# Each feed-forward layer with its norms as one program

### What is the reference?

```python
def rms_norm(x, g):
    xf = x.astype(jnp.float32)
    y = xf * lax.rsqrt(jnp.mean(xf * xf, axis=-1, keepdims=True) + RMS_EPS)
    return (y * g.astype(jnp.float32)).astype(x.dtype)

def conv_ffn(x, w_up, conv_w, conv_b, w_down):      # w_up 1024 x 5632, w_down 2816 x 1024
    h = x @ w_up
    h = depthwise causal convolution of width 3 along the sequence + conv_b
    a, u = jnp.split(h, 2, axis=-1)
    return (jax.nn.gelu(a, approximate=True) * u) @ w_down

for l in range(2):
    h = rms_norm(x, norm_g[l, 0])
    h = rwkv7_time_mix(h, ...) if l == 0 else swa_sink_attention(h, k_sh, v_sh, ...)
    x = x + rms_norm(h, norm_g[l, 1])
    h = conv_ffn(rms_norm(x, norm_g[l, 2]), w_up[l], conv_w[l], conv_b[l], w_down[l])
    x = x + rms_norm(h, norm_g[l, 3])
```

### What does the change do?

Norms, both ways up and both ways down of a layer become one program without a barrier inside. The norm ahead is made for each half by itself: the first half's at the start, the second half's during the first half's way down. The norm behind the first half and its residual (now all on GpSimd) are spread over the steps of the second half's way up. Sums of squares are taken as columns (one matmul of one column for 128 tokens and 128 features), the root is a power on GpSimd, and TensorE spreads it over the partitions into PSUM. PSUM holds three steps of the way up, as two banks serve the norms. Weights of the way down are asked for in steps 30 and 34 of the way up, those of the second way up during the first way down; six steps are asked for ahead where five were. The gelu is done in place. The part of the convolution that reaches into the half before is one add for each step, where it was two operations, with the products made once between the halves.

```diff
 def ffn(k, l):
+
     d = k.d
-    prenorm(k, 4 * l + 2, OFF_W, 1 if l == 0 else 2)
...
+    k.wreset(OFF_H)
...
+    h = A(8 * 1024, BF16).rearrange("p (c t) -> p c t", c=8)
+    G = A(22 * 1024, BF16).rearrange("p (k t) -> p k t", k=22)
...
+    NW, PF = 8, 6
+    wup = [A(8 * 128, BF16).rearrange("p (k f) -> p k f", k=8) for _ in range(NW)]
+    o = A(8 * 1024, F32).rearrange("p (c t) -> p c t", c=8)
+    e4 = A(4, F32)
+    rs = A(8, F32).rearrange("p (g t) -> p g t", g=2)
+    OFF_C = k.wtop
+    cv = [A(1024, F32) for _ in range(4)]
+    k.wreset(OFF_C)
+    sq = [A(8 * 512, BF16).rearrange("p (c t) -> p c t", c=8) for _ in range(2)]
+    cw = lambda kk, ch, n=1: k.par[:, 176 + (l * 3 + kk) * 44 + ch: 176 + (l * 3 + kk) * 44 + ch + n]
...
-    for hf in range(2):
-        k.wreset(TOP)
-        ffn_up(k, l, hf, G, halo, wdn, cw, cb)
-        k.wreset(TOP)
-        ffn_down(k, l, hf, G, wdn)
-
...
+    pair = lambda n: k.ps[:, (n % 3) * 1024:(n % 3 + 1) * 1024]
...
-        for n in range(PF):
-            load(n)
-        for n in range(44):
-            if n + PF < 44:
-                load(n + PF)
-            if n % 2 == 1:
-                i = n // 2
-                w.wait_ge(a_ge, inst * 22 + i + 1)
-                w.wait_ge(v_cv, inst * 44 + n + 1)
-                e.tensor_tensor(G[:, i, :], ga[i % 2], cv[n % 4], ALU.mult).then_inc(g_G, 1)
-        e.dma_start(out=wdn[0], in_=d["w_down"][l, 0, :, :, :]).then_inc(d_wdn[0], 16)
-        w.wait_ge(g_G, inst * 22 + 22)
...
     def pe(e, w):
-        for n in range(44):
-            N = inst * 44 + n
+        def up(hf, n):
+            N = base(hf) + n
             w.wait_ge(d_wup[N % NW], 16 * (N // NW + 1))
-            if N >= 4:
-                w.wait_ge(v_cv, N - 3)
+            w.wait_ge(v_nm, NM0 + 8 * (norm(PRE[hf], 1) + 1))
+            if n < 3:
+                w.wait_ge(v_do, 2 * down(hf, 0))
+                w.wait_ge(v_cv, base(hf))
+            else:
+                w.wait_ge(v_cv, N - 2)
             for g in range(2):
-                tg = hf * 2 + g
                 for kk in range(8):
-                    ins = e.matmul(k.bank((n % 4) * 2 + g), wup[N % NW][:, kk, :], hT[:, kk, 1 + tg * 512: 1 + (tg + 1) * 512],
-                                   start=kk == 0, stop=kk == 7)
+                    ins = e.matmul(k.bank((n % 3) * 2 + g), wup[N % NW][:, kk, :], h[:, kk, gs[g]], start=kk == 0, stop=kk == 7)
             ins.then_inc(p_up, 1)
 
+        def down_block(hf, oc, g, lo=0, hi=22):
+            m = down(hf, oc)
+            q = 2 * m + g
+            w.wait_ge(d_wdn[m % 2], 16 * (m // 2 + 1))
+            if lo == 0:
+                w.wait_ge(v_cv, base(hf) + 42 + min(oc, 2))
+                if 2 * oc + g >= 6:
+                    w.wait_ge(v_do, q - 5)
+            for kk in range(lo, hi):
+                w.wait_ge(g_G, 22 * (2 * l + hf) + kk + 1)
+                ins = e.matmul(k.bank((2 * oc + g + 4) % 6), wdn[m % 2][:, kk, :], G[:, kk, gs[g]], start=kk == 0, stop=kk == 21)
+            if hi == 22:
+                ins.then_inc(p_dn, 1)
+
+        def stat(stage, g):
+            Q = norm(stage, g)
+            if stage < 2:
+                w.wait_ge(a_ns, 8 * (4 * l + 2 * stage + g + 1))
+            else:
+                w.wait_ge(a_os, 16 * (2 * l + stage - 2) + 15 + g)
+            w.wait_ge(v_ne, Q)
+            for tb in range(4):
+                for c in range(8):
+                    ins = e.matmul(k.bank(6, tb, tb + 1), sq[g][:, c, tb * 128:(tb + 1) * 128], k.onesb[:, 0:1], start=c == 0, stop=c == 7)
+            ins.then_inc(p_ns, 1)
+
+        def spread(stage, g):
+            Q = norm(stage, g)
+            w.wait_ge(g_np, Q + 1)
+            w.wait_ge(v_nm, NM0 + 8 * Q)
+            for tb in range(4):
+                ins = e.matmul(k.bank(7, tb * 128, (tb + 1) * 128), rs[:, g, tb:tb + 1].to_broadcast([128, 128]), k.ident, start=True, stop=True)
+            ins.then_inc(p_nb, 1)
+
+        stat(0, 0)
+        stat(0, 1)
+        spread(0, 0)
+        spread(0, 1)
+        for hf in range(2):
+            for n in range(44):
+                up(hf, n)
+                if hf == 1 and n == 0: stat(2, 1)
+                if hf == 1 and n == 2: spread(2, 0)
+                if hf == 1 and n == 15: spread(2, 1)
+            for oc in range(8):
+                if oc == 0:
+                    down_block(hf, 0, 0, 0, 19)
+                    down_block(hf, 0, 1, 0, 19)
+                    down_block(hf, 0, 0, 19, 22)
+                    down_block(hf, 0, 1, 19, 22)
+                else:
+                    down_block(hf, oc, 0)
+                    down_block(hf, oc, 1)
+                if hf == 0 and oc == 0: stat(1, 0)
+                if hf == 0 and oc == 0: stat(1, 1)
+                if hf == 0 and oc == 1: spread(1, 0)
+                if hf == 0 and oc == 3: spread(1, 1)
+            stat(2 + hf, 0)
+            if hf == 1: stat(3, 1)
+        spread(3, 0)
+        spread(3, 1)
+
     def act(e, w):
-        for n in range(44):
-            N, i, ch = inst * 44 + n, n // 2, chan(n)
-            if n % 2 == 1:
-                w.wait_ge(g_G, inst * 22 + i - 1)
-            else:
-                w.wait_ge(a_ge, inst * 22 + i - 1)
+        def squares(stage, g):
+            Q = norm(stage, g)
+            w.wait_ge(p_ns, Q - 1)
+            if stage == 1:
+                w.wait_ge(g_G, 22 * (2 * l) + 22)
+                w.wait_ge(v_cv, base(0) + 44)
+            for c in range(8):
+                e.activation(sq[g][:, c, :], xs(c, stage, g), AF.Square).then_inc(a_ns, 1)
+
+        def out_square(hf, oc, g):
+            q = 2 * down(hf, oc) + g
+            w.wait_ge(v_do, q + 1)
+            if oc == 0:
+                w.wait_ge(p_ns, norm(1 + hf, g) + 1 if hf == 0 else norm(2, g) + 1)
+                w.wait_ge(g_G, 22 * (2 * l + hf) + 22)
+                w.wait_ge(v_cv, base(hf) + 44)
+            e.activation(sq[g][:, oc, :], o[:, oc, gs[g]], AF.Square).then_inc(a_os, 1)
+
...
+            N, ch = base(hf) + n, chan(n)
+            i = N // 2
             w.wait_ge(p_up, N + 1)
-            e.activation(cv[n % 4], banks(n), AF.Identity, bias=cb(ch), scale=cw(2, ch)).then_inc(a_cv, 1)
-            if n % 2 == 1:
-                w.wait_ge(v_cv, N)
...
-                e.activation(ga[i % 2], cv[(n - 1) % 4], AF.Gelu_apprx_tanh).then_inc(a_ge, 1)
+            w.wait_ge(g_G, i - 1)
+            if n < 4:
+                stage = 2 * hf
+                w.wait_ge(p_ns, norm(stage, 0) + 1 if n < 2 else norm(stage, 1) + 1)
+            e.activation(cv[n % 4], pair(n), AF.Identity, bias=cb(ch), scale=cw(2, ch)).then_inc(a_cv, 1)
+
+        def gate(hf, n):
+            w.wait_ge(v_cv, base(hf) + n)
+            e.activation(cv[(n - 1) % 4], cv[(n - 1) % 4], AF.Gelu_apprx_tanh).then_inc(a_ge, 1)
+
+        squares(0, 0)
+        squares(0, 1)
+        for hf in range(2):
+            for n in range(44):
+                conv(hf, n)
+                if n % 2 == 1:
+                    gate(hf, n)
+            if hf == 0:
+                squares(1, 0)
+                squares(1, 1)
+            for oc in range(8):
+                for g in range(2):
+                    out_square(hf, oc, g)
...
     def dve(e, w):
-        for n in range(44):
-            N, ch, C, ps = inst * 44 + n, chan(n), cv[n % 4], banks(n)
+        def taps(hf, n):
+            N, ch, C, ps = base(hf) + n, chan(n), cv[n % 4], pair(n)
             w.wait_ge(a_cv, N + 1)
...
             if hf == 0:
-                e.tensor_copy(halo[:, ch, :], ps[:, 1022:1024]).then_inc(v_cv, 1)
+                e.tensor_copy(halo[:, :, ch], ps[:, 1022:1024]).then_inc(v_cv, 1)
             else:
...
-                e.scalar_tensor_tensor(C[:, 0:2], halo[:, ch, :], cw(0, ch), C[:, 0:2], ALU.mult, ALU.add).then_inc(v_c3, 1)
-                w.wait_ge(v_c3, m + 1)
-                e.scalar_tensor_tensor(C[:, 0:1], halo[:, ch, 1:2], cw(1, ch), C[:, 0:1], ALU.mult, ALU.add).then_inc(v_cv, 1)
-        w.wait_ge(v_cv, inst * 44 + 44)
...
+                w.wait_ge(v_c2, l * 44 + n + 1)
+                e.tensor_tensor(C[:, 0:2], C[:, 0:2], hz[:, :, ch], ALU.add).then_inc(v_cv, 1)
+
...
+        def mean(stage, g):
+            Q = norm(stage, g)
+            w.wait_ge(p_ns, Q + 1)
+            w.wait_ge(g_np, Q)
+            e.tensor_scalar(e4, k.bank(6, 0, 4), 1.0 / D, 1e-6, ALU.mult, ALU.add).then_inc(v_ne, 1)
+
+        def normed(hf, g):
+            Q = norm(hf, g)
+            w.wait_ge(p_nb, Q + 1)
+            if hf == 1:
+                w.wait_ge(p_up, base(1))
+            for c in range(8):
+                e.scalar_tensor_tensor(h[:, c, gs[g]], xs(c, hf, g), k.pcol(4 * l + 2, c), k.bank(7), ALU.mult, ALU.mult).then_inc(v_nm, 1)
+
+        def down_out(hf, oc, g):
+            q = 2 * down(hf, oc) + g
+            w.wait_ge(p_dn, q + 1)
+            w.wait_ge(g_dx, 16 * (2 * l + hf))
```

(150 more changed lines are left out.)

79 lines of the change are left out of this document (1 added, 78 removed).

### What did one profiled run look like?

One profiled execution on the slowest core, in us unless ns is written; L12 is line 12 of the kernel. 1 busy time (PEld: TensorE's weight loads), 2 busy tenths in 40 slices (PEclk: granted clock), 3 DMA queues, 4 the chain that ended last, 5 costly groups with the idle time before them and its releaser, 6 DMA issues. The chain is left out here.

```text
span 2886.8 us, 66779 instructions; the slowest of 8 cores (2862.6 to 2886.8 us)
## 1 busy us (share of the span) xinstructions
PE 2181.0 (76%) x26240; PEld 1166.2 (40%) x26240; DVE 1615.5 (56%) x2267; ACT 1188.1 (41%) x1936; POOL 1085.4 (38%) x1053
## 2 busy tenths in 40 slices
PE   2378888888888364697949792889987399749974
PEld 0155655556555221243424341445544144314432
DVE  5355666666554166775178615456654577147825
ACT  2155665666555122343124311466654344104510
POOL 0345666666665233243054304011121144144413
PEclk7699999999999577798979896789977599879987
DMA  5321222221121240353324335111000144334432
GB/s 173 53 39 36 56 42 42 56 42 35 36 42 22 57 154 0 48 77 57 61 43 78 61 61 67 30 31 16 16 15 1 25 67 70 61 86 76 77 60 79
DMA packets 84532, 154.97 MB, mean 54 GB/s; under 512 B 33760, under 2 KB 35040, under 8 KB 82688
## 3 DMA queue, kind: packets, MB, share of 16 engines
q0 software_dynamic: 52480, 109.86, 23.3%
q1 hardware_dynamic: 31744, 40.84, 4.3%
HBM read 244.77 MB, written 15.73 MB: 90 GB/s over the span
## 5 line engine op out<-in xcount | busy, mean ns | idle before, releaser
L1227 PE MATMUL pp<-arena 128*128 128x512 bf16 x2816 | 618.6, 382 | 127.0 <-DMA arena<-w_up 127.0
L1227 PEld LDWEIGHTS pp<-arena 128*128 128x128 bf16 x2816 | 275.1, 98 | 470.1 <-issue 140.6
L1305 PE MATMUL pp<-arena 128*128 128x512 bf16 x1408 | 318.4, 387 | 62.1 <-PEq L97 62.1
L1214 POOL TENSOR_TENSOR arena<-arena 128x1024 bf16<-128x1024 f32 x88 | 207.4, 2357 | 360.5 <-DVE arena L1260 180.5
L1239 ACT ACTIVATE arena<-pp,par_sb 128x1024 f32<-128x1024 f32 x176 | 211.9, 1204 | 288.8 <-PE pp L1227 284.2
L1249 DVE SCALAR_TENSOR_TENSOR arena<-pp,par_sb,arena 128x1023 f32<-128x1023 f32 x176 | 225.6, 1282 | 126.7 <-ACT arena L1239 117.5
L1251 DVE SCALAR_TENSOR_TENSOR arena<-pp,par_sb,arena 128x1022 f32<-128x1022 f32 x176 | 225.5, 1281 | 18.4
L1305 PEld LDWEIGHTS pp<-arena 128*128 128x128 bf16 x1408 | 139.9, 100 | 236.8 <-issue 77.2
L798 ACT ACTIVATE arena<-pp 128x1536 bf16<-128x1536 f32 (+1 forms) x160 | 204.8, 1280 | 69.0 <-PE pp L622 56.3
L1328 DVE COPY arena<-pp 128x512 f32<-128x512 f32 x64 | 44.3, 692 | 328.2 <-PE pp L1305 328.2
L488 PE MATMUL pp<-arena 128*128 128x512 bf16 x768 | 201.1, 407 | 31.2 <-DVE arena L860 20.9
(11 more groups left out here) (225 smaller groups left out, 4704.6 us busy)
## 6 DMA issues: line engine op xcount, KB each, us to landing
arena<-w_up POOLq DMA_DIRECT2D x176, 256.0 KB, 4.5
arena<-w_rkv POOLq DMA_DIRECT2D x32, 768.0 KB, 7.2
arena<-w_down POOLq DMA_DIRECT2D x32, 704.0 KB, 6.3
arena<-x SPq DMA_DIRECT2D x8, 2048.0 KB, 22.5
arena<-w_q POOLq DMA_DIRECT2D x32, 256.0 KB, 4.4
y<-arena SPq DMA_DIRECT2D x32, 256.0 KB, 2.1
arena<-zs SPq DMA_DIRECT2D x4, 1024.0 KB, 25.4
hs<-arena SPq DMA_DIRECT2D x3, 1026.0 KB, 5.8
```

What stands on the lines that cost most here:

```text
L1214: e.tensor_tensor(G[:, i, :], ga[i % 2], cv[n % 4], ALU.mult).then_inc(g_G, 1)
L1227: ins = e.matmul(k.bank((n % 4) * 2 + g), wup[N % NW][:, kk, :], hT[:, kk, 1 + tg * 512: 1 + (tg + 1) * 512], start=kk == 0, stop=kk == 7)
L1305: ins = e.matmul(k.bank((oc % 2) * 2 + g), wdn[oc % 2][:, kk, :], G[:, kk, g * 512:(g + 1) * 512], start=kk == 0, stop=kk == 21)
```

### What were the times without the change?

| what | value |
|---|---|
| time, median of 3 runs | 2942.86 us (2895.64 to 3053.51) |
| the profiled execution | 2888.31 us, span of its slowest core 2886.8 us |
| spans of the 8 cores | 2862.6 to 2886.8 us |
| busy TensorE / VectorE / ScalarE / GpSimd | 76% / 56% / 41% / 38% |
| TensorE's mean granted clock | 0.866 |
| granted clock, way up of the first half, layer 0 | 1.00 |
| granted clock, way down of that half | 0.97 |
| granted clock, way up of the second half | 0.98 |

### Faster or slower?

The changed kernel takes 0.93 of the time before, with an interval of 0.9234 to 0.9366. The profiled executions stand at 2694.3 us and 2888.3 us, 194 us apart. In several timed runs of both kernels one half of the chip's cores was held at a lower clock, so the medians of all runs, 2820.99 us (2694.31 to 2926.94, 4 runs) against 2919.25 us, say little of the change, and the ratio leaves those runs out. 0.93 of the 2888.3 us, and the 2694.3 us of the profiled execution, lie in the predicted range of 2665 to 2785 us; the median of all four does not.

The account below looks back on a forecast made before the run. TensorE bounds the feed-forward stages; 30 + 37.5 + 21 + 9 - 8, some 90 to 100 us a layer, twice, takes 190 from the profiled 2888, near 2700. With timed runs up to 165 us higher: 2710 us, range 2665 to 2785.

Parts of the forecast that it names:

- The pauses between way up and way down: In both halves of each layer: TensorE's 15.1 and 15.9 us standing still go to nearly nothing, 30 us saved.
- Between the halves: Between the two halves of each layer: TensorE's gap of 39.2 us shrinks to about 1.5 us, 37.5 us saved.
- The head: Before each layer's first matmul up: about 48 us of norm becomes two norms, together near 27 us, 21 us saved.
- The tail: End of each layer, 34 us: still waits for sixteen GpSimd residual adds behind 5 us of statistics, 25.5 us, 9 us saved.
- What was to be given back: In first way down and second way up: waiting for squares, new statistics and spreads, VectorE stall; net loss near 8 us per layer.
- The way to a slower time: Over the layers' matmuls: 530 us without a pause lowers mean clock to about 0.75, adding some 310 us; chance of slower 0.02.

### Why was the prediction right, and where two of its terms were wrong?

**The main cause.** The change saves 194 us (2888.3 to 2694.3 us in the profiled executions, ratio 0.93) because TensorE, which bounds the feed-forward layers, no longer stands still between their stages: in each layer 15.1 and 15.9 us between way up and way down, 38.3 of 39.2 us between the halves, and 21.8 of the 47.9 us ahead of the first matmul are gone. These are 91 of the 98 us that the first of the two layers lost; the second lost 101. With the norm behind the first half, the residual and the norm ahead of the second half all run in turn between the halves (the kernel before had the first two there), and all else as changed, the kernel took 2764.2 us, and the gap between the halves was 50.4 us. With the way-down weights alone asked for late again it took 2741.6 us, and TensorE waited 13.2 to 13.8 us for them four times. The share of the head, 21.8 us a layer, is read from the traces alone.

**The pauses between way up and way down, right.** The prediction took both to nearly nothing, 30 us a layer; 31.0 us went. Two things are needed together, weights asked for ahead and no program boundary: in the old structure, with its boundary, the same early request took only 4.2 to 4.5 us from each pause and left 0.9937 of the time, and without the boundary but with the weights asked for late 13.2 to 13.8 us of each pause stay. That 38 matmuls run before the last three products are needed matters little: in plain order TensorE waits 2.3 to 2.8 us, and the kernel took 2695.0 us.

**Between the halves, right.** 37.5 us were predicted, 38.3 us went. 4.8 of the old 39.2 us were a barrier and the way of the first weights up, behind the last multiply-add (1477.0 to 1481.7 in the trace); the prediction did not name them, but its sum took the whole gap.

**The head, right.** Two norms of 512 tokens ahead of the first matmul where there were four, about 27 us predicted and 26.1 us measured from the table load. Here too 4.8 of the 21.8 us saved are the barrier and the weights' way ahead of the first matmul, and not norms.

**The tail, wrong.** The step was that sixteen residual adds on GpSimd at 1.26 us end the layer 25.5 us behind the last matmul, 9 us sooner. The adds did end there, 25.3 us behind it. But the next program starts another 8.9 us later, where the old layer's end had cost about 0.4 us behind VectorE's last operation, so 0.7 us was saved. The missing term is the time GpSimd needs from its last operation to the boundary. With the last eight adds on VectorE, GpSimd was done 15.7 us and not 25.4 behind the start of the first statistics at the end, its next instruction followed 9.3 us behind it again, and the kernel took 2672.3 us. With GpSimd's wait for its own last add taken away the distance stayed at 9.2 us. What it is made of is open: at the end of the old ways down the same distance is 2.0 us, at the end of attention 3.8, and neither the draining of GpSimd nor the way to the next code was tried by itself.

**What was to be given back, wrong in size and in sign.** The prediction took 8 us a layer off: 6.8 us of waiting for the squares in the first way down, new statistics and spreads at 6 us against 3.5 us of old statistics, and a stall of 2 us in the second way up. (The 8 us come out if the 3.5 us are taken once for each of the two ways down, 7.8; taken once, as it is written, they give 11.3.) In the trace the two ways down and the second way up together are 4.9 us shorter (+3.1, -7.3, -0.7), 13 us away from the forecast. About 7 of the 13 are a term that was left out, the slower clock behind each pause, shown below. The wait for the squares was 5.05 us and not 6.8. The old statistics with their last wait took 4.6 us in each way down and not 3.5. And the stall did not come. For 30 us of the second way up that hold the extra work, the busy times of TensorE, its weight loads, VectorE, ScalarE and GpSimd are, in this order (each with its count), and behind them the granted clock:

```profile
1440.00:1470.00 30.00, 30.00 (x141) 13.62 (x140) 28.33 (x33) 14.88 (x13) 22.42 (x19) 1.00 0.48 69
```

TensorE is busy for all 30.00 us, and VectorE for 28.3, so it keeps up, but barely.

The term left out is the clock. The windows of TensorE before the change (start and end, length, busy time, granted clock, share and GB/s of the transfers), ahead of and behind the first pause, and behind the gap between the halves:

```profile
1340.00:1343.00 3.00, 3.00 (x15) 1.00 0.02 5
1358.70:1362.00 3.30, 3.27 (x8) 0.50 0.42 65
1362.00:1366.00 4.00, 4.00 (x14) 0.66 0.64 127
1366.00:1370.00 4.00, 4.00 (x20) 1.00 0.00 0
...
1481.70:1485.70 4.00, 3.99 (x10) 0.50 1.11 198
```

The same after the change, where the way down begins without a pause, where it goes on after the waits for the squares, and at the start of the second way up:

```profile
1326.00:1330.00 4.00, 4.00 (x20) 1.00 0.00 0
1342.60:1346.60 4.00, 4.00 (x17) 0.51 0.36 54
1346.60:1350.60 4.00, 4.00 (x21) 1.00 0.22 41
1413.90:1418.00 4.10, 4.10 (x42) 1.00 0.32 40
```

Behind the 15.1 us pause TensorE is granted 0.50, the level of 1.2 GHz, and the first 88 matmuls down take 22.1 us, where the changed kernel's second way down, with no pause ahead of it, needs 76.14 us for 352, or 19.0 for 88. That is 3.0 us; behind the other three pauses of this kind it was 2.8, 2.7 and 1.9, and with the weights asked for late the way down behind 13.8 us of waiting took 77.54 us, 1.4 more, so the price is not fixed. The old second way up started at 0.50 too and took 155.3 us, some 3 us more than at the pace of 3.46 us a step that the changed one shows (448 matmuls in 96.95 us). Against that stand 1.9 us in the changed first way down, where the 44 matmuls behind the waits for the squares took 11.57 us and not 9.66. In layer 0 the clock thus gives back about 7 us. The Trainium skill says the same in "TensorE: Matmul & The Clock Gate", section "HAM oscillation — how this bites in real kernels": a wait for data lets the clock fall, and what follows starts cold; the trace agrees, 0.50 behind the pause and 1.00 without it.

**The sum, close in part by luck.** The terms of the prediction give 89.5 us a layer (30 + 37.5 + 21 + 9 - 8), 179 us for both and 2709 us, which fits the 2710 that it forecast; the "190" and "near 2700" are rounded up from them. Measured are 98.1 and 100.6 us, 199 in all; the first mixer, which the change doesn't touch, took 5.7 us more in this execution and attention 1.2 less, which makes 194. Per layer, 8 us of saving too many in the tail and 13 us too few in what was to be given back partly cancel, and that is why the forecast stands so close, not because each step was right.

**The way to a slower time did not come.** It was that stretches without a pause bring the granted clock down over the layers. In layer 0 the second way up ran at 1.00, the second way down at 1.00, and the core's mean over the whole kernel rose from 0.866 to 0.885.

### What carries over to other kernels?

Add up the pauses of the engine that bounds a stage, and ask for each what work of another half or layer could fill it; such a sum held here within 1 us for each pause of a layer. Add to it the slower matmuls right behind each pause, here 1.4 to 3 us, and look at which engine ends a program: the distance from its last operation to the next program's first is a term of its own. Asking for weights early paid little here, 4.2 of 15 us, while a program boundary stood behind the request.

### What did the runs show that was not expected?

GpSimd's end of a program. Behind its last add the next instruction of GpSimd came 9.2 or 9.3 us later in the changed kernel and in each of its five variants, with VectorE or GpSimd last and with or without a wait for its own add. Yet other engines had seen the last add's result at once: with the norms and the residual in turn between the halves, ScalarE began on it 0.1 us after its end. And in the middle of that program GpSimd itself went on with its next operation 6.1 us behind the last add, 0.2 us after the VectorE operation that it waited for, so the 9.3 us belong to the end of the program and not to the add. At the end of other programs the same distance was 2.0 us (the old way down), 3.8 (attention) and 4.5 (the old way up, with the weights asked for early).

VectorE held up by GpSimd. Two equal products of 128x44 in the changed kernel, one after the other on VectorE, and GpSimd's product of gate and value beside them:

```profile
1330.54 0.20 DVE L1300 TENSOR_TENSOR arena<-arena,par_sb 128x44 f32<-128x44 f32 x1
1330.58 2.38 POOL L1374 TENSOR_TENSOR arena<-arena 128x1024 bf16<-128x1024 f32 x1 [4.55 <-DVE arena L1292]
1330.66 2.35 DVE L1301 TENSOR_TENSOR arena<-arena,par_sb 128x44 f32<-128x44 f32 x1
```

The first took 0.20 us, the second 2.35 us and ended 0.05 us behind GpSimd's product. The Trainium skill, in "SBUF — State Buffer", section "SBUF: two separate sides", has a port pair that one of the two engines holds for its whole instruction, when VectorE reads two inputs from SBUF against a GpSimd operation that reads SBUF; the trace agrees with it in this pair. The old tail looks like the same thing: in the kernel before, GpSimd's multiply and VectorE's multiply-add, both with two SBUF inputs, took turns,

```profile
1757.08 12.49 POOL L1289 TENSOR_TENSOR arena<-arena 128x512 f32<-128x512 f32 x8 [4.62 <-DVE arena L1333]
1758.44 12.34 DVE L1337 SCALAR_TENSOR_TENSOR arena<-arena,par_sb 128x512 f32<-128x512 f32 x8 [1.51 <-POOL arena L1289]
```

at 1.56 us for each pair of operations: GpSimd's first multiply, with VectorE still waiting, took 1.26 us, the later ones 1.7, and VectorE's multiply-adds 1.66 to 1.75. In the changed kernel VectorE, with one input from PSUM, scales at 0.74 us beside adds of 1.22 us on GpSimd and neither holds up the other. That this is the port was not tried by itself, and the sum does not quite fit two operations that never overlap: the same form of VectorE operation took 0.67 us from start to start in the old norm ahead, where GpSimd was idle, and GpSimd's multiply 1.22 to 1.26 by itself, which in turn would be some 1.9 us a pair.
